# First feed-forward in two parts: SwiGLU tiles kept in DRAM, output product by column blocks

### What is the reference?

```python
def swiglu(h, w_in, w_out):
    a, b = jnp.split(h @ w_in, 2, axis=-1)
    return (jax.nn.silu(a) * b) @ w_out

def encoder_layer(x, h0_re, h0_im, hist, pos0, p):
    h = x + 0.5 * rms_norm(swiglu(rms_norm(x, p["ffn1_pre_g"]), p["ffn1_w_in"], p["ffn1_w_out"]), p["ffn1_post_g"])
    z = rms_norm(h, p["mix_pre_g"])
    proj = z @ p["w_in"] + p["b_in"]
    u_ssm = proj[..., :D_SSM]
    u_pool = proj[..., D_SSM:D_SSM + D_POOL]
    gates = jax.nn.sigmoid(proj[..., D_SSM + D_POOL:].astype(jnp.float32)).astype(x.dtype)
...
    merged = g_ssm * y_ssm + g_pool * y_pool
    h = h + rms_norm(merged @ p["w_out"], p["mix_post_g"])
    h = h + 0.5 * rms_norm(swiglu(rms_norm(h, p["ffn2_pre_g"]), p["ffn2_w_in"], p["ffn2_w_out"]), p["ffn2_post_g"])
```

### Which lines change?

The first feed-forward is cut in two. First all 22 SwiGLU tiles are made and stored, unsplit, in DRAM (`hid_dram`). Then they are read back, split, and multiplied block by block: the column blocks are now halves of the chunks, and the "late" one, which holds the own columns, comes first, with eight PSUM banks accumulating over all 22 tiles; then the "early" one in two passes, of output tiles 0 to 3 (`low`) and 4 to 7 (`high`), which read its hidden tiles twice. There is no accumulation in SBUF any more, only a copy of each finished bank. The late block's normalisations, residual and `u` product are placed inside `low` and `high`; four `pool` tiles and `gate 0` stand between `high` and the early `u`; gates 1 to 5 stand ahead of the first states step. Raw weight slots go from 3 to 4, split slots from 3 to 5, slots for own weights from 12 to 21; the input x stays in SBUF and is not read a second time. ScalarE's and VectorE's lists follow the same order. Core of the diff:

```diff
-RAW_SLOTS, SPLIT_SLOTS = 3, 3
+RAW_SLOTS, SPLIT_SLOTS, HID_SLOTS = 4, 5, 4
...
+def steps():
+    plan = [(IN, h, [("w", 2 * h), ("w", 2 * h + 1)]) for h in range(HT)]
+    plan += [(LATE, g, [("hid", (0, g)), ("w", W_OUT + 2 * g), ("w", W_OUT + 2 * g + 1)]) for g in range(HG)]
+    plan += [(LOW, g, [("hid", (1, g)), ("half", (g, 0))] + ([("mix", g - 1)] if 1 <= g <= 4 else [])) for g in range(HG)]
+    plan += [(HIGH, g, [("hid", (1, g)), ("half", (g, 1))]) for g in range(HG)]
+    out, at, ring = [], 0, 0
+    for what, i, pieces in plan:
+        made = []
+        for kind, n in pieces:
+            made.append(Piece(at, None if kind == "mix" else ring, kind, n))
...
-OWN_SLOTS = 12
+OWN_SLOTS = 21
...
-MIX_ORDER = [(what, int(i)) for what, i in (step.split() for step in """
-    pool 0, pool 1, pool 2, pool 3, gate 0, states 0, gate 1, ends 0, states 1, gate 2, gate 3, ends 1, y 0, states 2, gelu 0,
-    gate 4, gate 5, ends 2, y 1, states 3, gelu 1, gate 6, gate 7, ends 3, y 2, gate 8, gelu 2, gate 9, gate 10, y 3, gate 11,
-    gelu 3, gate 12, gate 13, gate 14, gate 15""".split(","))]
...
+SECOND = words("""
+    late 0, late 1, late 2, late 3, late 4, late 5, late 6, late 7, late 8, late 9, late 10,
+    low 0, low 1, low 2, stat 2, low 3, spread 2, low 4, low 5, low 6, low 7, low 8, low 9, low 10,
+    high 0, high 1, stat 3, ulate 0, high 2, spread 3, ulate 1, high 3, ulate 2, high 4, high 5, ulate 3,
+    high 6, high 7, high 8, high 9, high 10,
+    pool 0, pool 1, pool 2, stat 4, pool 3, spread 4, gate 0""")
+
+
+MIX_ORDER = words("""
+    gate 1, gate 2, gate 3, gate 4, gate 5, states 0, gate 6, ends 0, states 1, gate 7, gate 8, ends 1, y 0, states 2,
+    gelu 0, gate 9, gate 10, ends 2, y 1, states 3, gelu 1, gate 11, gate 12, ends 3, y 2, gate 13, gelu 2, gate 14,
+    y 3, gate 15, gelu 3""")
...
+        def piece_source(p):
+            if p.what == "hid":
+                return hid_dram[p.i[0], p.i[1]].rearrange("p k c -> p (k c)")
+            if p.what == "half":
+                g, side = p.i
+                return a["w_prefix"][W_OUT + 2 * g:W_OUT + 2 * g + 2, :, BW * side:BW * side + BW].rearrange("u p c -> p u c")
+            return a["w_prefix"][W_MIX + p.i if p.what == "mix" else p.i]
+
+        def load_piece(sp, p):
+            n = p.at
+            if n >= RAW_SLOTS:
+                sp.wait_ge(w_ready, n - RAW_SLOTS + 1)
+            if p.what == "hid":
+                b, g = p.i
+                for s in (b, NB + b):
+                    sp.wait_ge(hid_stored[s], 16 * (g + 1))
+            raw = w_raw[n % RAW_SLOTS]
+            if p.what == "half":
+                raw = raw.rearrange("p (u c) -> p u c", u=2)
+            sp.dma_start(raw, piece_source(p)).then_inc(w_loaded[n % RAW_SLOTS], 16)
+
+        def store_hid(sp, h):
+            for b in range(NB):
+                n = NB * h + b
+                sp.wait_ge(h_mul, n + 1)
+                sp.dma_start(hid_dram[b, h // 2, :, h % 2, :], hid_out[n % HID_SLOTS]).then_inc(hid_stored[n % HID_SLOTS], 16)
...
-        def pe_out(pe, g):
-            s = OUT[g]
-            pe.wait_ge(w_ready, s.unit + 2)
-            pe.wait_ge(hid_ready, 4 * g + 4)
-            if g == 0:
-                pe.wait_ge(row_done, 2)
-            if 5 <= g <= 8:
-                pe.wait_ge(prep_ev, 3 * (g - 4))
-            for m in range(DT):
-                for b in range(NB):
-                    n = 16 * g + 2 * m + b
-                    if n >= 4:
-                        pe.wait_ge(acc_added, n - 3)
-                    for k in range(2):
-                        i = (s.unit + k) % SPLIT_SLOTS
-                        hs = (2 * g + k) % 4
-                        mm = three(C[n % 4][:, :], (w_hi[i][:, m * P:(m + 1) * P], w_lo[i][:, m * P:(m + 1) * P]),
-                                   (hid_hi[b][:, hs, :], hid_lo[b][:, hs, :]), k == 0, k == 1)
-                    mm.then_inc(pe_block, 1)
-        ADDED = 16 * (HG - 2)
-        def fin_bank(n):
-            return FIN_RING[n % 7]
-        def pe_fin(pe):
-            def part(n, ks):
-                b, m = divmod(n, DT)
-                for k in ks:
-                    hi, lo, _ = split_place(FIN.unit + k)
-                    hs = (2 * FIN.i + k) % 4
-                    mm = three(fin_bank(n)[:, :], (hi[:, m * P:(m + 1) * P], lo[:, m * P:(m + 1) * P]),
-                               (hid_hi[b][:, hs, :], hid_lo[b][:, hs, :]), k == 0, k == 3)
-                return mm
-            pe.wait_ge(acc_added, ADDED)
-            pe.wait_ge(w_ready, FIN.unit + 2)
-            for n in range(4):
-                part(n, (0, 1))
-            pe.wait_ge(w_ready, FIN.unit + 4)
-            pe.wait_ge(hid_ready, 2 * HT - 1)
-            for n in range(4):
-                part(n, (2, 3)).then_inc(pe_block, 1)
-            pe.wait_ge(ta_done, 2 * HT)
-            pe.wait_ge(tb_done, 2 * HT)
-            for n in range(4, 16):
-                if n >= 7:
-                    pe.wait_ge(acc_added, ADDED + n - 6)
-                if n == 8:
-                    pe.wait_ge(hid_ready, 2 * HT)
-                part(n, range(4)).then_inc(pe_block, 1)
-                if n == 9:
-                    stat(pe, 2)
-                if n == 10:
-                    spread(pe, 2)
+        def pe_late(pe, g):
+            hid, *weights = STEP[LATE, g].pieces
+            for kk, p in enumerate(weights):
+                pe.wait_ge(w_ready, p.at + 1)
+                k = 2 * g + kk
+                for m in range(DT):
+                    if k == 0 and m == 0:
+                        pe.wait_ge(row_done, 2)
+                        pe.wait_ge(prep_ev, 12)
+                    if k == 0 and m == 4:
+                        pe.wait_ge(ta_done, 2 * HT)
+                    if k == 0 and m == 6:
+                        pe.wait_ge(tb_done, 2 * HT)
+                    mm = three(OUT_BANK[m][:, :], tile_of(p, m), half_of(hid, kk), k == 0, k == HT - 1)
+                    if m == DT - 1 or k == HT - 1:
+                        mm.then_inc(pe_block, 1)
+        def pe_early(pe, what, g):
+            hid, p = STEP[what, g].pieces[:2]
+            pe.wait_ge(w_ready, p.at + 1)
+            for kk in range(2):
+                k = 2 * g + kk
+                for m in range(4):
+                    if k == 0:
+                        pe.wait_ge(acc_added, (0 if what == LOW else DT) + m + 1)
+                    mm = three(C[m][:, :], tile_of(p, 4 * kk + m), half_of(hid, kk), k == 0, k == HT - 1)
+                    if k == HT - 1 or (m == 3 and kk == 1):
+                        mm.then_inc(pe_block, 1)
...
             def gate(b):
-                n = 2 * h + b + 1
+                n = NB * h + b
                 dve.wait_ge(pe_block, in_block(h, 1, b))
                 tt(tb[:, b, :], B[b][:, :], rstd[:, cols(b)], ALU.mult).then_inc(tb_done, 1)
-                dve.wait_ge(silu_done, n)
-                dve.wait_ge(tb_done, n)
-                tt(tb[:, b, :], tb[:, b, :], ta[:, b, :], ALU.mult).then_inc(h_mul, 1)
-                dve.wait_ge(hid_hi_done, n)
-                tt(hid_lo[b][:, h % 4, :], tb[:, b, :], hid_hi[b][:, h % 4, :].bitcast(F32), ALU.subtract).then_inc(hid_ready, 1)
+                if n >= HID_SLOTS:
+                    dve.wait_ge(hid_stored[n % HID_SLOTS], 16 * (n // HID_SLOTS))
+                dve.wait_ge(silu_done, n + 1)
+                dve.wait_ge(tb_done, n + 1)
+                tt(hid_out[n % HID_SLOTS], tb[:, b, :], ta[:, b, :], ALU.mult).then_inc(h_mul, 1)
...
-        def dve_out(dve, g, between=None):
-            s = OUT[g]
-            for m in range(DT):
-                for b in range(NB):
-                    n = 16 * g + 2 * m + b
-                    if (m, b) == (1, 1):
-                        for u in splits(s, 0):
-                            split_lo(dve, u)
-                    if (m, b) == (3, 0) and between:
-                        between()
-                    dve.wait_ge(pe_block, s.block + 2 * m + b + 1)
-                    dst = acc[b][:, m, :]
-                    if g == 0:
-                        cp(dst, C[n % 4][:, :]).then_inc(acc_added, 1)
-                    else:
-                        dve.wait_ge(acc_added, n - 15)
-                        tt(dst, dst, C[n % 4][:, :], ALU.add).then_inc(acc_added, 1)
-
-        def dve_fin_add(dve, n):
-            b, m = divmod(n, DT)
-            dve.wait_ge(pe_block, FIN.block + n + 1)
-            dve.wait_ge(acc_added, ADDED)
-            tt(acc[b][:, m, :], acc[b][:, m, :], fin_bank(n)[:, :], ALU.add).then_inc(acc_added, 1)
+
+        def dve_evict(dve, b, m):
+            dve.wait_ge(pe_block, out_block(b, m))
+            cp(acc[b][:, m, :], OUT_BANK[m % (8 if b == 0 else 4)][:, :]).then_inc(acc_added, 1)
+
+        def square_out(act, b, m):
+            act.wait_ge(acc_added, DT * b + m + 1)
+            square(act, 2 + 2 * b, m, acc[b][:, m, :])
+
...
-        def pe_u(pe, b, tiles, between):
```

(156 more changed lines are left out.)

613 lines of the change are left out of this document (293 added, 320 removed).

### Where does the old version spend its time?

The page is one execution under the profiler, slowest core; times in us unless marked ns, Lnnn a source line. Parts: engine busy times, 40 slices in busy tenths (PEclk is TensorE's granted clock), DMA queues, the critical chain, the costliest instruction groups (busy, mean ns, idle before and its releaser), DMA issues.

```text
span 1074.9 us, 13710 instructions; the slowest of 8 cores (1069.2 to 1074.9 us)
## 1 busy us (share of the span) xinstructions
PE 1032.6 (96%) x5544; PEld 888.4 (83%) x5544; DVE 552.9 (51%) x976; ACT 223.1 (21%) x372; POOL 122.8 (11%) x231
## 2 busy tenths in 40 slices
PE   6999999999999999999999999999886998899997
PEld 4888888888888888888888888888766898899997
DVE  6353555456555466757667365346952873322202
ACT  5332021111111211112011120233453011220000
POOL 6300000057000000000000000024443300000000
PEclk8999999999999999999999999999989879999999
DMA  8031011110211130624306247110277917968880
GB/s 259 22 102 48 32 59 59 40 59 21 78 40 59 40 79 27 118 77 95 87 33 116 73 92 226 40 59 21 79 260 208 295 40 222 339 224 286 281 279 23
DMA packets 50078, 123.46 MB, mean 115 GB/s; under 512 B 9824, under 2 KB 23648, under 8 KB 49248
## 3 DMA queue, kind: packets, MB, share of 16 engines
q1 hardware_dynamic: 48288, 120.21, 38.0%
q10 hardware_dynamic: 1728, 2.38, 0.6%
HBM read 112.77 MB, written 11.89 MB: 116 GB/s over the span
## 4 chain that ended last, share of the span: by engine, by line
PE 89%; DVE 6%; issue 2%; DMA 2%; ACT 1%; SPq 0%; POOL 0%; DVEq 0%; POOLq 0%; ACTq 0%
PE bank L318 23%; PE bank L320 22%; PE bank L319 22%; PE bank L1306 8%; PE bank L1332 4%; PE bank L919 3%; DVE z_parts_sb L408 2%; PE bank L1216 2%; PE bank L1247 1%; PE bank L1032 1%; DVE ta_sb L574 1%; PE bank L1099 1%; DMA x_reg_sb<-x 1%; PE bank L1102 1%; DMA y_dram<-tb_sb 1%
## 5 line engine op out<-in xcount | busy, mean ns | idle before, releaser
L318 PE MATMUL bank<-z_parts_sb,split_parts_sb 128*128 128x512 f32 x736 | 290.0, 394 | 8.7 <-DVE z_parts_sb L408 6.6
L320 PE MATMUL bank<-z_parts_sb,split_parts_sb 128*128 128x512 f32 x736 | 288.0, 391 | 0.0
L319 PE MATMUL bank<-z_parts_sb,split_parts_sb 128*128 128x512 f32 x736 | 287.7, 391 | 0.0
L318 PEld LDWEIGHTS bank<-z_parts_sb,split_parts_sb 128*128 128x128 f32 x736 | 138.9, 189 | 42.1 <-DVE z_parts_sb L408 6.4
L320 PEld LDWEIGHTS bank<-z_parts_sb,split_parts_sb 128*128 128x128 f32 x736 | 138.8, 189 | 29.1
L319 PEld LDWEIGHTS bank<-z_parts_sb,split_parts_sb 128*128 128x128 f32 x736 | 139.2, 189 | 28.4
L318 PE MATMUL bank<-hid_parts_sb,split_parts_sb 128*128 128x512 f32 x336 | 131.0, 390 | 0.2 <-DVE z_parts_sb L299 0.2
L320 PE MATMUL bank<-hid_parts_sb,split_parts_sb 128*128 128x512 f32 x336 | 130.7, 389 | 0.0
L319 PE MATMUL bank<-hid_parts_sb,split_parts_sb 128*128 128x512 f32 x336 | 130.7, 389 | 0.0
L560 DVE TENSOR_TENSOR acc_reg_sb<-acc_reg_sb,bank 128x512 f32<-128x512 f32 x128 | 86.0, 686 | 49.3 <-PE bank L320 48.7
L299 DVE TENSOR_TENSOR split_parts_sb<-raw_reg_sb,split_parts_sb 128x1024 fp32r<-128x1024 f32 x67 | 82.6, 1243 | 52.7 <-ACT split_parts_sb L294 52.0
(11 more groups left out here) (269 smaller groups left out, 1081.3 us busy)
## 6 DMA issues: line engine op xcount, KB each, us to landing
raw_reg_sb<-w_prefix SPq DMA_DIRECT2D x70, 512.0 KB, 4.0
z_own_sb<-w_own SPq DMA_DIRECT2D x68, 512.0 KB, 6.0
hid_own_sb<-w_own SPq DMA_DIRECT2D x35, 512.0 KB, 5.6
tables_dram<-x_reg_sb SPq DMA_DIRECT2D x12, 512.0 KB, 6.8
x_reg_sb<-x SPq DMA_DIRECT2D x8, 512.0 KB, 11.4
x_reg_sb<-x SPq DMA_DIRECT2D x2, 2048.0 KB, 14.5
tables_dram<-taps_dram SPq DMA_DIRECT2D x32, 64.0 KB, 3.2
hid_own_sb<-tables_dram SPq DMA_DIRECT2D x1, 2048.0 KB, 10.0
```

Source lines behind the costliest of these rows:

```text
L318: nc.tensor.matmul(out, lh, rh_, start=first, stop=False)
L319: nc.tensor.matmul(out, lh, rl, start=False, stop=False)
L320: return nc.tensor.matmul(out, ll, rh_, start=False, stop=last)
```

### How fast was the old version?

| | |
|---|---|
| time, median of 3 runs | 1077.68 us (1077.02 to 1077.79) |
| profiled execution, slowest core | 1074.9 us (cores 1069.2 to 1074.9 us) |
| TensorE busy | 1032.6 us, 96% of the span |
| VectorE, ScalarE, GpSimd busy | 552.9, 223.1, 122.8 us |
| VectorE adding `out` results to the accumulator (L560) | 128 of 686 ns, 86.0 us |
| VectorE low parts of weights (L299), ScalarE high parts (L294) | 67 of 1243 ns, 67 of 1047 ns |
| HBM read, written | 112.77 MB, 11.89 MB; mean 116 GB/s |

### What happened to the run time?

The kernel now needs 3.1% more time.

The changed kernel takes 1108.58 us (median, 1107.03 to 1120.48), the kernel before 1077.74 us beside it: a ratio of 1.0306, 95% interval 1.0273 to 1.0340. It is slower by 31 us and lies outside the predicted range. The experiments ran on two other chips, where the kernel before took 1099.1 and 1094.4 us.

A forecast was written before the change was run, and what follows sets the result against it. TensorE was taken to bound the first feed-forward, at 0.226 us a matmul. A 4 us gain up to `u`, against later states, uncovered y and 1.5 us for the clock, summed to +2.5 us: 1080 us, range 1069 to 1090.

The forecast's parts named there:

- The matmuls are the same and VectorE's additions are off the path: First feed-forward: the number of matmuls is kept, and removing 86 us of VectorE additions is worth nothing.
- Most of the 14.2 us of waiting ahead of `u` go: Two blocks of `u`: waits of 8.0 us for split inputs and 6.2 us for sums of squares mostly vanish.
- About 2 us before the early `u` and about 7 us inside it: New TensorE waits: about 2 us for the early normalisation chain, about 7 us for VectorE's eight residual tiles (23 us).
- About 1 us where `high` waits for banks of `low`, nothing else in the output product: Output product of the first feed-forward: about 1 us of new waiting, where `high` needs the banks of `low`.
- The way from the last `u` to the first states step is covered as before, and shortened by some 3 us: Way of `u` through DRAM, 7.6 us uncovered before: gates 1 to 5 cover it, some 3 us shorter; states begin 3 us later.
- y stays bare: Reading back of y: of five tiles moved forward, one (2.1 us) preceded the last y step; the others had covered this reading.
- The clock: Allowance of 1.5 us for TensorE's clock falling in longer idle stretches.

### Why was the prediction wrong?

The kernel became 31 us slower (1077.7 to 1108.6 us), where the forecast was 2.5 us and the range ended at 1090 us.

The main cause: the new order leaves TensorE idle in two places where it did not stand before, inside the first pass of the early block (`low`) and between `u` and the glu product. On core 2 it idles 12.9 us between 600 and 720 us, where it was 0.2 us, and waits 30.0 us for own weights, the state-space part and y, where it was 10.2 us. The normalisations that the change set out to hide gained only 2.8 us there (7.6 to 4.8 us). In all that core idles 29.3 us more, and its span grew by 28.0 us. On the slowest core 25.4 us are idle time and 6.9 us are longer busy time for the same matmuls.

- "The matmuls are the same and VectorE's additions are off the path": right. TensorE has 5544 matmuls in both, and VectorE's 65 us less brought nothing: TensorE is busy 569.2 of 570 us from 30 to 600 us, with the additions and without them.
- "Most of the 14.2 us of waiting ahead of `u` go": this reading was wrong. Of the 8.0 us for z parts 6.6 us stand at the start of the kernel, in the first normalisation, and stay there; ahead of and inside `u` it was 1.4 us, and with the 6.2 us for sums 7.6 us in all. After, the wait for sums is gone and 4.1 us for z parts stand there. Counted from 7.6 us, the forecast's own sum comes to about 9 us and not 2.5 us, still inside its range.
- "About 2 us before the early `u` and about 7 us inside it": right in size. TensorE waited 2.9 us ahead of it. Inside, the 87 matmuls from 809.2 to 834.0 us took 24.9 us, where 0.226 us each would be 19.7 us: 5.2 us lost, 1.2 us as waits and the rest with the clock at 0.73 from 810 to 820 us. VectorE's eight tiles of the residual chain took 22.2 us (805.05 to 827.2 us), where 23 us were expected. The cause was as forecast too, as the timelines of VectorE and GpSimd show (start, us, what):

```profile
808.37 0.74 DVE L493 SCALAR_TENSOR_TENSOR z_parts_sb<-x_reg_sb,vecs_sb,z_parts_sb 128x512 fp32r<-128x512 f32 x1
...
809.81 1.71 POOL L427 TENSOR_TENSOR ssum_sb<-sq_sb 128x512 f32<-128x512 f32 x1 [10.54 <-ACT sq_sb L405]
...
810.30 1.77 DVE L493 SCALAR_TENSOR_TENSOR z_parts_sb<-x_reg_sb,vecs_sb,z_parts_sb 128x512 fp32r<-128x512 f32 x1
```

The slow one starts while GpSimd adds squares (809.81 to 811.52 us). The Trainium skill, "SBUF — State Buffer", section "SBUF: two separate sides", says that a VectorE operation with two inputs in SBUF and a GpSimd operation that reads SBUF lock each other out for a whole instruction; this pair of rows agrees.

- "About 1 us where `high` waits for banks of `low`, nothing else in the output product": this step failed. TensorE idled 13.0 us there on the slowest core: 8.9 us for splits, 2.8 us for the banks and 1.3 us for the late block's statistic. The forecast counted matmuls and left out that each 24 of them (5.4 us) need two pieces split by ScalarE and VectorE, while both also do the late block's squares and residual. ScalarE stood with its eight squares for 10 us in program order, for the most part at GpSimd's pace of 1.3 us an addition, and no piece was split and no raw slot freed; later each step took 6.1 us. Reading the hidden tiles at a sixteenth of their size left the waits of 6.4 and 4.3 us in place, so the traffic of these reads is not what costs. With the squares spread over three steps the wait for splits went, but one of 8.3 us for their sum came, and the glu product started only 4.3 us earlier. With the statistic moved a step later as well, 8.0 us of idle time stayed in this stretch on core 2. So the order accounts for part of it. Whether the rest comes from the amount of splits, squares and residual work or from an order that was not tried stays open.
- "The way from the last `u` to the first states step is covered as before, and shortened by some 3 us": this step failed too. The last matmul of `u` ended 22.8 us later (837.2 against 814.3 us on the slowest core) where about 6 us were forecast, for the most part by the loss in the output product above and the own tiles ahead of it. The way from there was not shortened but grew from 18.6 to 21.1 us. The forecast looked at u and its reads and not at what else stands in SyncE's list. Gate 5's weights are issued behind eight small reads, and gate 7's behind 16 reads and two tables of 2 MB; TensorE waited 7.3 and 9.2 us for them. Gate 7's tile took 17.8 us from issue to landing, where the median of such tiles is 5.6 us in the whole kernel and 20.1 us between 835 and 880 us, with a DMA share of 0.98 from 860 to 900 us. The Trainium skill, "DMA: Bandwidth & Descriptors", section "Queues, rings and completion order", says that each DMA engine takes descriptors of a ring in their order; the trace agrees, with this tile landing late behind 4 MB issued just before it. Putting the own tiles ahead of the reads removed both waits and started the glu product 7.8 us earlier. The first of the two gave nothing, as u's own store then took 7.5 us in place of 2.0 us.
- With both orders mended together the glu product started 14.1 us earlier, and 14.6 us were then missing to the kernel before. So these two orders are shown to cost half of the loss.
- "y stays bare": right. TensorE's wait for y rose from 4.4 to 10.9 us, since one gate and not five stands behind the last y step. With the own tiles put back behind the early `u`, and two of the late `u` tiles in their place as cover of the early block's chain, the kernel was 9.5 us faster on the same chip and the wait for y fell from 10.2 to 5.5 us. This run also moved some reads of u, so the 9.5 us are not those of the cover alone.
- The clock: 1.5 us were allowed for it. The same matmuls took 6.9 us longer on the slowest core, and 1.3 us less on core 2.

With all these orders mended, the ratio to the kernel before was 1.0102, against 1.029 for the changed kernel on the same chip. The 1% that stays stands beside 10.1 us of idle time in the first pass of the early block. That the two-part form could do without it was not shown.

### What carries over to other kernels?

Before you count a wait as something to win, find when it happens: a total over the whole kernel can hold waits of another stage. Where TensorE is full, a change that keeps its work can only lose time through what feeds it. So for each new stretch compare matmul time per step with the splits, squares and adds of that step, engine by engine in program order, and look for a block of work that is paced by a slower engine ahead of the feed. For each tile that TensorE needs next, find what stands ahead of it in the issuing engine's list, in commands and in bytes. Work that can run at any time is the cover for latencies: place it where the longest chain has nothing else, and don't spend it where other matmuls are ready.

### What did the runs show of the hardware?

- The same program ran at another pace on another chip: the kernel before took 1077.7 us on one and 1094.4 us on another. In the changed kernel 640 matmuls of the second feed-forward (TensorE never waiting) took 74.37 us on core 2 of the first chip and 82.07 us on core 2 of the other, at a mean granted clock of 0.98 and 0.91 in the stretch from 930 us on. Whole times are best compared as ratios taken on one chip.
- A gap can cost more than its length. In the changed kernel the clock was 0.74 and 0.75 between 840 and 880 us, where TensorE waited 7.3 and 9.2 us, and an own tile behind the first of these waits took 4.0 us where it takes 2.0 us at full clock.
- A store of 256 KB took 2.0 us from issue to landing in one order and 7.5 us in another, behind nine loads of 512 KB that another engine had issued. That these loads are the cause was not tested by itself.
